# Row norms split into sums by parts, a centred and scaled turn, and weights applied per channel

**Profiler page.** The page is one execution under the profiler, slowest core; times in us unless marked ns, Lnnn a source line. Parts: engine busy times, 40 slices in busy tenths (PEclk is TensorE's granted clock), DMA queues, the critical chain, the costliest instruction groups (busy, mean ns, idle before and its releaser), DMA issues.

```text
span 2492.3 us, 30658 instructions
## 1 busy us (share of the span) xinstructions
PE 2032.0 (82%) x11898; PEld 1485.1 (60%) x11898; DVE 884.2 (35%) x1824; ACT 724.4 (29%) x1158; POOL 81.0 (3%) x99
## 2 busy tenths in 40 slices
PE   6769888888696679888887569877999869778997
PEld 6755444444394544444443468675897868577896
DVE  4941111111344321111111555544444456434443
ACT  4320100101245211001001345333544445334452
POOL 1900000000000000000000000000000000000000
PEclk9979999999797779999998789788999989788998
DMA  7157999999840559999998432242455423223551
GB/s 258 35 205 297 422 422 422 422 422 421 336 162 26 188 205 421 422 422 422 422 422 348 119 127 91 69 129 76 155 176 158 132 92 111 84 68 114 173 183 54
DMA packets 146941, 575.32 MB, mean 231 GB/s; under 512 B 12578, under 2 KB 24764, under 8 KB 97692
## 3 DMA queue, kind: packets, MB, share of 16 engines
q1 hardware_dynamic: 144636, 566.72, 59.6%
q0 software_dynamic: 2208, 7.28, 1.0%
HBM read 572.91 MB, written 1.05 MB: 230 GB/s over the span
## 4 chain that ended last, share of the span: by engine, by line
PE 59%; DMA 18%; DVE 10%; ACT 5%; SPq 4%; issue 2%; DVEq 0%; ACTq 0%; POOL 0%; PEldq 0%; PEld 0%; POOLq 0%
PE PS L626 56%; DMA raw_more<-in_expert_w_up_dram 11%; DMA raw<-in_expert_w_up_dram 6%; SPq L495 4%; DVE gb L1508 1%; DVE w_lo L1410 1%; PE PS L700 1%; DVE al L1432 1%; ACT PS L1094 1%; ACT L1094 1%; ACT sp L1094 1%; PE PS L1017 1%; ACT ah L1094 0%; PE PS L953 0%; DVE x L1468 0%
## 5 line engine op out<-in xcount | busy, mean ns | idle before, releaser
L1410 DVE TENSOR_TENSOR w_lo<-raw,w_hi 128x1024 fp32r<-128x1024 f32 (+3 forms) x324 | 379.8, 1179 | 422.6 <-ACT w_hi L1089 419.7
L1089 ACT ACTIVATE w_hi<-raw 128x1024 fp32r<-128x1024 f32 (+3 forms) x324 | 326.0, 1015 | 396.8 <-PE PS L626 376.3
L626 PE MATMUL PS<-ah,w_hi 128*128 128x256 f32 x1216 | 354.2, 291 | 15.9 <-DVEq L398 8.3
L626 PE MATMUL PS<-al,w_hi 128*128 128x256 f32 x1216 | 351.4, 289 | 0.0
L626 PE MATMUL PS<-ah,w_lo 128*128 128x256 f32 x1216 | 351.1, 289 | 0.0
L626 PEld LDWEIGHTS PS<-ah,w_hi 128*128 128x128 f32 x1216 | 241.0, 198 | 18.4 <-DVE al L1432 9.0
L626 PEld LDWEIGHTS PS<-al,w_hi 128*128 128x128 f32 x1216 | 240.9, 198 | 0.1
L626 PEld LDWEIGHTS PS<-ah,w_lo 128*128 128x128 f32 x1216 | 240.5, 198 | 0.0
L626 PE MATMUL PS<-raw_more,xe 128*32 128x512 f32 x1024 | 137.1, 642 | 51.7 <-DMA raw_more<-in_expert_w_up_dram 51.7
L626 PE MATMUL PS<-w_hi,ah 128*128 128x512 f32 (+4 forms) x408 | 159.8, 392 | 22.3 <-DVEq L398 13.9
L626 PE MATMUL PS<-raw,xe 128*32 128x512 f32 x1024 | 140.3, 660 | 45.4 <-DMA raw<-in_expert_w_up_dram 43.7
(11 more groups left out here) (312 smaller groups left out, 2519.7 us busy)
## 6 DMA issues: line engine op xcount, KB each, us to landing
raw<-in_expert_w_up_dram SPq DMA_DIRECT2D x128, 1024.0 KB, 25.9
raw_more<-in_expert_w_up_dram SPq DMA_DIRECT2D x128, 1024.0 KB, 26.2
raw<-in_expert_w_down_dram SPq DMA_DIRECT2D x64, 1024.0 KB, 23.2
raw_more<-in_expert_w_down_dram SPq DMA_DIRECT2D x64, 1024.0 KB, 22.9
raw<-in_mlp_w_dram SPq DMA_DIRECT2D x128, 512.0 KB, 3.9
raw<-in_cross_wkv_dram SPq DMA_DIRECT2D x32, 512.0 KB, 4.0
raw<-in_odd_w_qkv_dram SPq DMA_DIRECT2D x24, 512.0 KB, 8.4
raw<-in_even_w_in_dram SPq DMA_DIRECT2D x20, 512.0 KB, 9.4
```

What stands on the lines that cost most here:

```text
L626: return pe.matmul(outp, lhsT, rhs, start=start, stop=stop, skip_group_check=True)
L1089: act.activation(tile_view(w_hi, d % CNV, d), tile_view(raw, slots[n], d), ACT.Copy).then_inc(hi_ready, 1)
L1410: dve.tensor_tensor(tile_view(w_lo, d % CNV, d), tile_view(raw, slots[n], d), tile_view(w_hi, d % CNV, d), ALU.subtract).then_inc(lo_ready, 1)
```

**Old kernel.**

- time, median of 3: 2494.86 us (2494.44 to 2496.07)
- profiled execution: 2494.01 us, span 2492.3 us
- TensorE matmul busy: 2032.0 us (82%)
- VectorE busy: 884.2 us (35%)
- ScalarE busy: 724.4 us (29%)
- chain that ended last, by engine: TensorE 59%, DMA 18%, VectorE 10%, ScalarE 5%, SyncE's sequencer 4%, issue 2%
- TensorE's waits for the rows of `lnp` (L1479): 68.6 us in 6 waits, the longest 36.6
- mean granted TensorE clock: 0.889 of full speed

**Reference program.**

```python
def layer_norm(x, g, b):
    xf = x.astype(jnp.float32)
    mu = jnp.mean(xf, axis=-1, keepdims=True)
    var = jnp.mean(jnp.square(xf - mu), axis=-1, keepdims=True)
    y = (xf - mu) * lax.rsqrt(var + LN_EPS)
    return (y * g + b).astype(x.dtype)

def rmsnorm(x, g):
    xf = x.astype(jnp.float32)
    y = xf * lax.rsqrt(jnp.mean(xf * xf, axis=-1, keepdims=True) + EPS)
    return (y * g.astype(jnp.float32)).astype(x.dtype)

# first block, DEPTH = 2: conv mixer in layer 0, stick-breaking attention in layer 1
    x = layer_norm(DEEPNORM_ALPHA * x + mix, ln_mix_g[layer], ln_mix_b[layer])
    ffn = hierarchical_moe(x, ...)      # router x @ w + b, two of 32 experts a token
    x = layer_norm(DEEPNORM_ALPHA * x + ffn, ln_ffn_g[layer], ln_ffn_b[layer])
# second block, DEPTH = 2
for l in range(DEPTH):
    h = h + hybrid_mixer(rmsnorm(h, attn_norm[l]), ...)   # 22 maps: 6 MLA, 12 difference, 4 MoBA
    h = h + memory_cross_attention(rmsnorm(h, cross_norm[l]), rmsnorm(mem, mem_norm[l]), ...)
    h = h + squared_relu_mlp(rmsnorm(h, mlp_norm[l]), mlp_w1[l], mlp_w2[l])
return rmsnorm(h, final_norm)
# in hybrid_mixer, o_b being the output of the difference heads
    o_b = rmsnorm(o_b, sub_norm) * (1.0 - lam_init)
```

**Modification.**

- Layer norms: the sums (`bn_stats`) follow each half of the residual add. After the root the rows are centred and scaled in two column halves into a new buffer (`yrow`, or `lnp`'s place for the RMS rows `xn`); gain and bias go on per channel after the turn (in the copy to `xT`), from three new pairs of column sets (`colC`) that are loaded at the start. The residual's own rows (`ln_rows`) are written while TensorE turns and routes, or in the first two matmul groups of the QKV product. The norm after the experts of layer 1 keeps its row form.
- RMS norms: ScalarE squares each half of the channels as soon as it is added; rows, turns and splits go by parts, and the next matmuls wait for one pair of channel tiles at a time (`me.fresh`) in place of all. The turns write banks 4 to 7 where they wrote 0 to 3.
- The barriers around these norms are dropped, four in each layer of the second block. What gpsimd loads by stage numbers is renumbered; the barrier that releases the first router loads now comes after the sums of the norm ahead of it.
- The difference heads' norm moves from behind the last map into steps 21 and 22 of the loop over maps.
- The first `combine` of an expert stage, on zeroed operands, moves ahead of the wait for the routing result.

```diff
-        ROUTER_FROM, POS_FROM, MEM_FROM, FINAL_FROM = (2, 8), 12, (2, 18), 31
+        ROUTER_FROM, POS_FROM, MEM_FROM, FINAL_FROM = (2, 6), 9, (2, 14), len(before) + len(middle) + 2 * n_moe + len(after) - 2 * FF // TW * KG
...
+            for j, (name, l) in enumerate(LN_COLUMNS):
+                param(prmC[8 * j:8 * j + 8, :], a[name][l].rearrange("(k p) -> k p", p=P))
...
+                if me.fresh:
+                    me.wait(turn_ready)
+                    me.fresh -= 1
...
-            def turn(src, kts=KT, wait=True, c0=0):
-
-                if wait:
-                    me.wait(rows_ready)
+            def turn(src, kts=KT, wait=True, b0=0, pieces=1, signal=turned):
+
                 for b in range((kts + 1) // 2):
+                    if wait and b % (4 // pieces) == 0:
+                        me.wait(rows_ready)
                     for kt in range(2 * b, min(2 * b + 2, kts)):
                         for half in range(NH2):
                             c = (kt % 2) * T + half * P
-                            last = pe.transpose(PS[:, b, c:c + P], src[:, half, c0 + kt * P:c0 + (kt + 1) * P], ident[:, :])
-                    last.then_inc(turned, 1)
+                            last = pe.transpose(PS[:, b0 + b, c:c + P], src[:, half, kt * P:(kt + 1) * P], ident[:, :])
+                    last.then_inc(signal, 1)
...
+                turn(yrow, b0=4, pieces=2)
                 me.wait(router_loaded, 64)
+                for kt in range(KT):
+                    if kt % 2 == 0:
+                        me.wait(xT_ready)
+                    for half in range(NH2):
+                        last = mm(PS[:, 0, half * 64:half * 64 + NR], xT[:, kt, half * P:half * P + P], rw[:, kt, :],
+                                  kt == 0 and half == 0, kt == KT - 1)
+                last.then_inc(logits_done, 1)
+                me.wait(zeroed)
                 for half in range(NH2):
-                    for kt in range(KT):
-                        last = mm(PS[:, 0, half * 64:half * 64 + NR], xT[:, kt, half * P:half * P + P], rw[:, kt, :], kt == 0, kt == KT - 1)
-                last.then_inc(logits_done, 1)
+                    for nb, rows in ((0, slice(0, 2 * CAP)), (1, slice(2 * CAP, P))):
+                        mm(PS[:, 4 + 2 * nb + half, :], back[rows, 1, half * P:(half + 1) * P], ye[rows, :], True, False)
                 me.wait(member_ready)
...
-            turn(x)
-            me.barrier()
             router_and_experts(0)
-            turn(x)
-            me.barrier()
+            turn(yrow, b0=4, pieces=2, signal=y_turned)
+            me.fresh = KG
...
-            def squares(src):
+            def squares(nb):
                 for half in range(NH2):
-                    last = f(PSf[:, half * D:half * D + D], src[:, half, :], ACT.Square, accum_out=stat[:, 12 + half:13 + half])
-                last.then_inc(ssq_done, 1)
+                    me.wait(res_done)
+                    last = f(PS[:, 4 + 2 * nb + half, :], x[:, half, nb * TW:(nb + 1) * TW], ACT.Square, scale=D ** -0.5,
+                             accum_out=stat[:, SSQ + 2 * nb + half:SSQ + 2 * nb + half + 1])
+                if nb == 1:
+                    last.then_inc(ssq_done, 1)
+
+            def wide_and_squares(tiles=KG):
+
+                me.wide_half(tiles, False)
+                me.n += tiles
+                me.d += tiles
+                me.pump(me.d - 1 + CNV - 1 - 3)
+                squares(0)
+                me.pump(me.d - 1 + CNV - 1)
+                squares(1)
...
-            def rows_split():
-
-                me.wait(rows_ready)
+            def router_and_experts(layer):
+
+                root()
+                g0 = 16 * layer
                 for b in range(4):
                     me.wait(turned)
-                    last = f(xT[:, 2 * b:2 * b + 2, :].rearrange("p k t -> p (k t)"), PS[:, b, :], ACT.Copy)
-
-            def router_and_experts(layer):
-
+                    for kt in (2 * b, 2 * b + 1):
+                        last = f(xT[:, kt, :], PS[:, 4 + b, (kt % 2) * T:(kt % 2 + 1) * T], ACT.Identity, scale=colC[:, g0 + kt:g0 + kt + 1],
+                                 bias=colC[:, g0 + 8 + kt:g0 + 9 + kt])
+                    last.then_inc(xT_ready, 1)
...
+            for b in range(4):
+                me.wait(t_ready)
+                f(ah[:, 2 * b:2 * b + 2, :].rearrange("p k t -> p (k t)"), xT[:, 2 * b:2 * b + 2, :].rearrange("p k t -> p (k t)"), ACT.Copy).then_inc(turn_hi, 1)
...
+                    if step == N_MAPS:
+                        me.wait(root_in)
+                        f(stat[:, 124:136], stat[:, 112:124], ACT.Sqrt).then_inc(root_out, 1)
...
-                for nb in range(2):
-                    me.wide_half(KG, False)
-                me.barrier()
-
-                squares(x)
+                wide_and_squares()
+
                 root()
-                split_banks(KT, gain=row + ROW_CROSS)
+                split_banks(KT, 4, gain=row + ROW_CROSS)
...
+                    if each:
+                        last.then_inc(turn_ready, 1)
...
+            def piece_stats(c):
+
+                for half in range(NH2):
+                    last = dve.bn_stats(stat[:, 64 + 12 * half + 6 * c:70 + 12 * half + 6 * c], x[:, half, c * TW:(c + 1) * TW])
+                return last
+
+            def add_wide(factor, norm, tiles=KG):
                 for nb in range(2):
-                    me.wide_half(add_wide.tiles, True)
+                    me.wide_half(tiles, True)
                     for half in range(NH2):
                         last = stt(out=x[:, half, nb * TW:(nb + 1) * TW], in0=x[:, half, nb * TW:(nb + 1) * TW], scalar=factor,
                                    in1=PS[:, 4 + 2 * nb + half, :], op0=ALU.mult, op1=ALU.add)
-                me.link(last)
-            add_wide.tiles = KG
-
-            def layer_norm():
-
-                for half in range(NH2):
-                    for c in range(2):
-                        last = dve.bn_stats(stat[:, 64 + 12 * half + 6 * c:70 + 12 * half + 6 * c], x[:, half, c * TW:(c + 1) * TW])
-                me.link(last)
+                        if norm == "rms":
+                            last.then_inc(res_done, 1)
+                    if norm == "ln":
+                        me.link(last)
+                        last = piece_stats(nb)
+                if norm == "ln":
+                    me.link(last)
+
+            def ln_root():
+
                 for half in range(NH2):
                     last = dve.bn_aggr(stat[:, 88 + 2 * half:90 + 2 * half], stat[:, 64 + 12 * half:76 + 12 * half])
                 me.link(last)
                 for half in range(NH2):
                     last = ts(stat[:, 14 + half:15 + half], stat[:, 89 + 2 * half:90 + 2 * half], LN_EPS, None, ALU.add)
                 me.link(last)
-                dve.drain().then_inc(root_in, 1)
-                me.wait(ln_loaded, 32)
-                for half in range(NH2):
-                    last = stt(out=x[:, half, :], in0=x[:, half, :], scalar=stat[:, 88 + 2 * half:89 + 2 * half], in1=lnp[:, 0, :],
-                               op0=ALU.subtract, op1=ALU.mult)
-                me.link(last)
-                me.wait(root_out)
-                me.link(dve.reciprocal(stat[:, 18:20], stat[:, 16:18]))
-                for half in range(NH2):
-                    last = stt(out=x[:, half, :], in0=x[:, half, :], scalar=stat[:, 18 + half:19 + half], in1=lnp[:, 1, :],
-                               op0=ALU.mult, op1=ALU.add)
-                me.link(last)
-                dve.drain().then_inc(ln_used, 1)
-
-            def rms_rows(src, dst):
+                root()
+
+            def ln_plain_rows():
+
+                for c in range(2):
+                    cols = slice(c * TW, (c + 1) * TW)
+                    for half in range(NH2):
+                        last = ts(yrow[:, half, cols], x[:, half, cols], stat[:, 88 + 2 * half:89 + 2 * half], stat[:, 18 + half:19 + half],
+                                  ALU.subtract, ALU.mult)
+                    last.then_inc(rows_ready, 1)
...
+            def ln_rows(half):
+
+                me.link(stt(out=x[:, half, :], in0=x[:, half, :], scalar=stat[:, 88 + 2 * half:89 + 2 * half], in1=lnp[:, 0, :],
+                            op0=ALU.subtract, op1=ALU.mult))
+                me.link(stt(out=x[:, half, :], in0=x[:, half, :], scalar=stat[:, 18 + half:19 + half], in1=lnp[:, 1, :],
+                            op0=ALU.mult, op1=ALU.add))
+
+            def rms_root():
                 me.wait(ssq_done)
-                me.link(ts(stat[:, 14:16], stat[:, 12:14], 1.0 / D, RMS_EPS, ALU.mult, ALU.add))
+                me.link(stt(out=stat[:, 14:16], in0=stat[:, SSQ:SSQ + 2], scalar=RMS_EPS, in1=stat[:, SSQ + 2:SSQ + 4], op0=ALU.add, op1=ALU.add))
                 root()
-                for half in range(NH2):
-                    last = ts(dst[:, half, :], src[:, half, :], stat[:, 18 + half:19 + half], None, ALU.mult)
```

(192 more changed lines are left out.)

40 lines of the change are left out of this document (12 added, 28 removed).

**Predicted.** TensorE bounds the dense stages, DMA the expert stages; around norms TensorE idles behind a serial chain. 20 + 4 + 2.6 + 12 + 9.2 + 5 - 1.3 - 2.5 - 2 = 47 us less, to 2448 us, range 2434 to 2464.

**After the run.** Run time went down by 2.3%.

The changed kernel takes 2438.24 us (median of 4, 2433.95 to 2441.75) against 2494.65 us (2494.3 to 2496.07): ratio 0.977, 95% interval 0.9758 to 0.9781, so 56.4 us less. The profiled execution took 2440.23 us. The four executions of the changed kernel lie 7.8 us apart. Those of the kernel before lie 1.8 us apart here, but 8.1 us (2491.75 to 2499.81) in the 13 beside the last experiments, so a few us between two medians mean little.

A forecast was written before the change was run, and what follows sets the result against it.

The forecast's parts named there:

- the first RMS norm: First RMS norm, ahead of the five such norms forecast at about 4 us each: 2.5 us less.
- Five norms, 4 us each: Five RMS norms, last add to next matmul: squares hidden 1.5, rows earlier 0.7, matmul earlier 1.8; 20 us in all.
- Rows by halves: RMS norms: the rows start half as late, 0.7 us less in each of five norms.
- The split by parts ahead of the output projections: Before the output projection: handing over the split by parts gives 1.3 us, twice.
- the final norm: Final RMS norm: 1.5 us less.
- Difference heads' norm, 6 us twice: Between last chunk's copy and turn, 7.6 us mostly vanish but the last map's copies are delayed: 6 us, twice.
- Layer norms of the first block: Sums to matmul, 13.8 us: row passes leave the path, root's table load joins, 4.6 less; attention layer's norm as much.
- The combine ahead of the routing's end: Expert stages: the combine moved ahead of the routing's end saves about 2.5 us a layer.
- last layer norm: Last layer norm: loses about 1.3 us.
- Six more parameter loads: Added parameter loads at 0.3 us of issue each: about 2.5 us lost with the transpose.
- The first router loads: Released 2.5 us later, taking up to 9.6 us to land: first norm gains nothing and loses about 2 us.
- The strongest way to the other side: Squares and heads' root delay ScalarE's conversions; ten stages' matmuls lack tiles, some 5 us each: 2500 us; slower given 0.02.

**Why the prediction held, and where its steps missed.**

**Main cause.** The 56 us come mostly from TensorE's idle time in the second block, in which it waited for a norm's serial chain. Between a wide product and the next, in five norms, idle and turn together fell from 59.4 to 39.1 us; two stages of maps lost 14.6 us, the two turns before the output projections 2.8, the end 1.7: 39.4 of the 53.8 us between the two profiled spans. Of the rest, 10.8 us are a higher granted clock in the same matmuls, and 4.0 the first block. With the difference heads' norm put back, the first matmul waiting for all splits, the barriers back and the squares after all adds, the kernel took 2488.05 us, 50 us more. In its profile 40.2 us of this lie in the second block, where the idle time is again that of before; 7.6 lie ahead of it, mostly since the same wait also holds up the QKV product of the first block (3.8 us) and the barrier the first RMS norm.

**How near the sum came: in part luck.** 47 us were forecast and 56.4 measured. The forecast terms together gave 43 us in the profile, 7 short in the first block and 3 over in the second; a gain of 10.8 us from the clock, which the prediction didn't have, took the total past it.

**Five norms, 4 us each: right.** From the last add to the next matmul the chain was to lose 4 us in each; the five gaps gave 20.3 us, 20 were forecast. The parts are shown singly. With the first matmul waiting for all splits the gap grew by 1.8 to 1.9 us (1.8 forecast), and the kernel, in which the QKV product and the output projections wait likewise, took 2461.41 us, 23 more; 18 of these are idle time in the trace, the other 5 slower dense stretches. With the squares begun after all adds it grew by 1.6 to 1.8 us (1.5 forecast), and the kernel took 2444.96 us, 7 more, with 10 us more of idle time in its trace and faster dense stretches. Rows by halves gave 0.5 us (0.7 forecast): the turn waits 0.9 us for half the rows where it waited 1.4 for all. The split by parts ahead of the output projections gave 1.4 us twice (1.3 forecast), and the final norm 1.7 (1.5 forecast).

**The barriers themselves: hardly anything.** The prediction gave them no term. With all four a layer put back the kernel took 2441.88 us, 4 more, within the scatter of four executions. In its trace the five gaps grew by 2.8 us, and most of that is the one that stands behind a split and ends the hand-over by parts (the gap there 9.8 us for 7.4). None of the others cost more than 0.5 us.

**Difference heads' norm, 6 us twice: mechanism right, size short.** Moved beside the last maps, the norm's serial chain was to leave the path, at the price of later copies of the last map. 7.5 and 7.1 us went, 2.6 us more in all than forecast. The delay of the last maps' copies that was charged against it isn't seen in the trace: the root and the rows fit beside the last maps' value matmuls, whose last groups follow each other 2.76 us apart in either kernel. Moved alone in the kernel before, it took both stages down by 14.2 us and the time to 2478.53 us from 2495.44, 10 to 20 us less by the interval of the ratio. Put back alone in the changed kernel, it gave the stages their 14.6 us back, but the median rose by 7 us only: a median of four executions doesn't resolve such a difference.

**Layer norms of the first block: this step missed.** A net gain of 11 us was forecast up to the second block's first projections, 4 were measured. The term for the norm behind the first experts, from the sums to the matmul, was 4.6 us and measured 2.2 (11.6 for 13.8). The turn does come 2.6 us sooner behind the sums, but the first matmul follows 5.5 us after the turn begins, where it was 5.1, and 3.7 in the RMS norms. The timeline of the changed kernel (start us, us, engine, line, operation) shows what stands between:

```profile
676.52 1.92 DVE L1491 TENSOR_SCALAR yrow<-x,stat 128x512 f32<-128x512 f32 x4
...
678.35 2.35 DVE L1426 TENSOR_TENSOR w_lo<-raw,w_hi 128x1024 fp32r<-128x1024 f32 x2
...
680.62 1.90 DVE L1757 TENSOR_SCALAR xT<-PS,colC 128x256 f32<-128x256 f32 x4
...
683.22 0.55 PE L634 MATMUL PS<-ah,w_hi 128*128 128x256 f32 x1 [1.90 <-issue]
```

VectorE first splits two weight tiles (2.35 us), which stand in its order before the gains and biases that the first matmul needs, as they stood before the split in the kernel before. The gains and biases are a new pass of 0.5 us per channel tile. The 69.7 us of QKV matmuls then took 70.7. In the attention layer the gap from the output projection's last matmul to the router's first shrank from 14.3 to 8.5 us, 5.8 less (4.6 forecast), but the router's 32 small matmuls ran at the lower clock level (granted clock 0.50, for 0.80 before). First the kernel before, then the changed one (min, median and max ns of one):

```profile
L626 PE MATMUL PS<-rw,xT x32: 279/279/409, 867.9 to 872.1; 128*128 128x36 f32 x32
```

```profile
L634 PE MATMUL PS<-rw,xT x32: 264/408/408, 864.0 to 870.4; 128*128 128x36 f32 x32
```

That took 2.1 us back (6.7 us for 4.6). The combine ahead of the routing's end gave 1.6 and 3.0 us up to the end of the first expert's first 32 matmuls (2.5 forecast for each); 0.8 us of this are gone again by the end of the second expert stage. From the last layer norm's sums to the first RMS norm's squares 1.8 us were lost (1.3 forecast), and the first RMS norm gave 2.0 (2.5 forecast). No run undid the layer norms' part.

**Costs: right in kind.** The two that were charged, for the added loads, lie in the first block. Six more parameter loads with their transpose put the first matmul 1.7 us later (2.5 forecast). The first router loads are released later, as their barrier now stands behind the sums; the router's bias was issued at 161.5 in place of 156.8 us and landed 10.0 us later, so from the layer's last matmul to the router product it took 2.2 us longer (2 forecast). These rows are causes read from the trace; no run undid them.

**The clock: a term that the prediction didn't have.** Twelve dense stretches of the second block took 571.9 us for 582.6, 10.8 us less, the same matmuls. Shorter idle time isn't shown to be its cause: with all four parts undone, and 60 us in the five gaps, the stretches took 573.4 us, 9.2 of the 10.8 us less than before. Which part of the change brings it stays open; the other banks of the turns, the rows by halves and the first block were still changed in that run. The same 384 matmuls behind a gap of 12.4 us, in the kernel before with the difference heads' norm moved alone, had a granted clock of 0.94 and took 48.9 us in one layer, and 1.00 and 46.3 us in the other. The page "TensorE: Matmul & The Clock Gate" of the Trainium skill (section "What's actually happening") says that the monitor which gates the clock runs free of the kernel, so that the moment of the rise depends on where the first matmul falls. These two layers agree with it, but no run here moved a stage by itself to test it.

**The strongest way to the other side**, matmuls of ten stages that start late, some 5 us each, as the squares and the root hold up the conversion of the weight tiles, didn't come: in the RMS norms of the second block the first matmul follows the last transpose at once (1619.25 + 3.67 = 1622.92).

**What to carry to other kernels.**

Where the bottleneck engine waits for a serial chain between two stages, count the gap from its last instruction to its next, and hand over by the smallest part that the next instruction needs: here the partial hand-over gave as much per norm as the overlapped sums, and the barriers alone next to nothing. Work that needs only early results belongs beside the last steps of the stage, if another engine waits there anyway; a pass put between turn and matmul should, by the trace of the first block, stand ahead of look-ahead work in its engine's order (this was not tried). When a change moves stages in time, compare the matmul stretches at their granted clock before crediting or blaming the change for them, and trust the gaps of the trace over a difference of two medians of a few us.

**What the runs showed of the hardware.**

- TensorE's granted clock behind a gap isn't a function of the gap: 11.7 us of gap were followed by a stretch at 1.00 (23.3 us for 192 matmuls), 11.5 us by one at 0.88 (26.0 us for the same matmuls).
- A barrier of three engines behind an add and its squares added 0.2 to 0.5 us to three gaps, and a fourth came out 0.8 shorter, as its turn ran faster; with one behind the split, which ends an overlap, the gap grew by 2.4 (9.8 us for 7.4).
- One kernel's executions spread over as much as 8 us: 2491.75 to 2499.81 us in 13 executions of the kernel before, 2433.95 to 2441.75 in four of the changed one. Three executions of the kernel before, by chance within 1.6 us, had made it look far smaller.
- A table load of ScalarE stands in the chain ahead of the root in two of the five gaps, those before the MLPs, 1.28 us each, and those gaps are 8.4 us for 7.4 in the other three, where the root follows the squares without one. The Trainium skill gives about 1283 ns for one (page "ScalarE: Activation LUTs", section "What ACT_TABLE_LOAD costs"), and the trace agrees. The section adds a drain of about 1380 ns to every switch; none shows here, as the load begins 0.02 us behind the squares and the root 0.01 us behind the load:

```profile
1706.60 1.33 ACT PS L1106 x4
...
1707.95 1.28 ACT L1106
...
1709.24 0.21 ACT stat L1106
```
